# Value units of the memory two at a time, three K/V units in the first attention round, and a new order of some VectorE and TensorE work

## What was changed

`kv(n)` joins two V units into a step `v_pair` where both are due; the first attention round takes three units instead of two. In `v_pair` the memory rows are the stationary operand as before, but both ring buffers move behind it: 16 matmuls of 256 columns for two units, one full PSUM bank, one copy by ScalarE. The other changes: the three operations on `PI` are spread between projection steps of VectorE, and TensorE's `impulse` steps stand behind the last projection; `toeplitz()` stands behind all attention rounds; the sums of squares all use bank 7, with fitting waits; in the cross-attention VectorE normalises a head ahead of the next two queries.

```diff
@@ -81,7 +81,16 @@
     def kv(n):
-        return [("kv", left.pop(0)) for _ in range(n)]
+        out = []
+        while n:
+            if n > 1 and KV_UNITS[left[0]][0] == "V" and left[0] % 2 == 0:
+                out.append(("v_pair", left.pop(0)))
+                left.pop(0)
+                n -= 2
+            else:
+                out.append(("kv", left.pop(0)))
+                n -= 1
+        return out
     s = [("squares", 0), ("u", 0), ("rstd", 0), ("squares", 1)] + kv(2) + [("u", 1), ("squares", 2), ("rstd", 1)] + kv(2) + [("u", 2), ("rstd", 2)]
@@ -89,7 +98,7 @@
         s += [("scores", i)] if i < NT else []
-        s += kv(2 if i < NT else 1) + ([("values", i - 1)] if i else [])
+        s += kv(3 if i == 0 else 2 if i < NT else 1) + ([("values", i - 1)] if i else [])
         more = 4 if i >= INPUTS_FROM else 0
@@ -114,7 +123,7 @@
     for x in SCHEDULE:
-        s += {"kv": lambda: [KV_UNITS[x[1]]], "project": lambda: [("in", y) for y in INPUTS[HELD:]], "out_b": lambda: [("out", k) for k in range(4, 8)],
+        s += {"kv": lambda: [KV_UNITS[x[1]]], "v_pair": lambda: [KV_UNITS[x[1]], KV_UNITS[x[1] + 1]], "project": lambda: [("in", y) for y in INPUTS[HELD:]], "out_b": lambda: [("out", k) for k in range(4, 8)],
               "gate": lambda: [("glu", 0), ("glu", 1)] + [("out", k) for k in range(4)]}.get(x[0], list)()
@@ -324,7 +333,7 @@
             kv_ld[l] = [sem(f"x{l}_{x}_loaded") for x in ("keys", "values")]
-            cv[l] = Events(sem(f"x{l}_vec"), ["q0", "q1", "kb", "q2", "q3", "mx0", "q4", "q5", "rc0", "nm0", "mx1", "q6", "q7", "rc1", "nm1", "vb",
+            cv[l] = Events(sem(f"x{l}_vec"), ["q0", "q1", "kb", "q2", "q3", "mx0", "rc0", "nm0", "q4", "q5", "mx1", "rc1", "nm1", "q6", "vb", "q7",
                                               "mx2", "rc2", "nm2", "mxB", "mx3", "rcB", "rc3", "nm3", "obB"])
@@ -515,9 +524,6 @@
             do(dv.tensor_tensor(PR[:], PR[:], T3[:], ALU.subtract))
-            do(dv.tensor_tensor(PI[:], pw(AR, 0), ch(BBI), ALU.mult))
-            do(dv.tensor_tensor(T3[:], pw(AI, 0), ch(BBR), ALU.mult))
-            mark["P"] = do(dv.tensor_tensor(PI[:], PI[:], T3[:], ALU.add))
             for t in range(4):
@@ -547,12 +553,14 @@
             ev(dv.tensor_tensor(QR[:, 0, :], PS[:, 0, 0:TAIL], tail, ALU.mult), "kr")
+            do(dv.tensor_tensor(PI[:], pw(AR, 0), ch(BBI), ALU.mult))
             dv.wait_ge(w_used, NTH["in", "v"] + 1)
...
             ev(dv.tensor_tensor(KB[:, 0:TAIL], QR[:, 0, :], COS[:], ALU.mult), "kc")
+            do(dv.tensor_tensor(T3[:], pw(AI, 0), ch(BBR), ALU.mult))
             q_scaled(0)
@@ -560,6 +568,7 @@
             ev(dv.tensor_tensor(KB[:, AHEAD_T:TAIL], KB[:, AHEAD_T:TAIL], PASTK[:], ALU.add), "kp")
+            mark["P"] = do(dv.tensor_tensor(PI[:], PI[:], T3[:], ALU.add))
             for j in range(4):
@@ -634,9 +643,8 @@
                     half_rotation(64, i - 1)
-                if i == 3:
-                    toeplitz()
-
...
+            toeplitz()
             for quarter in range(4):
@@ -716,12 +724,12 @@
                     largest(h, PS[0:AW - h0, 5 + h % 2, 0:NMEM], NX[0:AW - h0, h % 2, :])
+                    normalised(h)
                     if h < 2:
                         query(2 * h + 4)
+                        if h == 1:
+                            blend(1, "vb")
                         query(2 * h + 5)
-                    normalised(h)
-                    if h == 1:
-                        blend(1, "vb")
                 largest("B", PS[:, 0, 0:NMEM], NX[:, 2, :])
@@ -866,6 +874,7 @@
                     pe.wait_ge(mem_ld, 16)
+                if n == 1:
                     pe.wait_ge(xrs, 1)
@@ -882,6 +891,20 @@
+            def v_pair(n):
...
+                b = 6 + n // 2 % 2
+                pe.wait_ge(kv_copy, n - 2 if KV_UNITS[n - 1][0] == "V" or b == 7 else n - 1)
+                first, second = weights(KV_UNITS[n]), weights(KV_UNITS[n + 1])
+                slot = (taken[0] - 2) % RING
+                assert slot < RING - 1
+                both = W[:, slot:slot + 2, :]
+                for m in range(2):
+                    for k in range(KT):
+                        mm = pe.matmul(PS[:, b, m * NMEM:(m + 1) * NMEM].rearrange("p (u c) -> p u c", u=2), MR[:, k, m * P:(m + 1) * P],
+                                       both[:, :, k * P:(k + 1) * P], start=k == 0, stop=k == KT - 1, skip_group_check=True)
+                mm.then_inc(w_used, 2)
@@ -927,10 +950,8 @@
                         if c:
-                            pe.wait_ge(kv_copy, c + 1)
-                        if c == 2:
-                            pe.wait_ge(xrs, 2)
-                        pe.matmul(PS[:, 6 + c % 2, 0:PCH[c].stop - s0], ONES[:], ACC[:, c % 2, 0:PCH[c].stop - s0], start=True, stop=True).then_inc(xtot, 1)
+                            pe.wait_ge(kv_copy, 2 * c)
+                        pe.matmul(PS[:, 7, 0:PCH[c].stop - s0], ONES[:], ACC[:, c % 2, 0:PCH[c].stop - s0], start=True, stop=True).then_inc(xtot, 1)
@@ -942,23 +963,22 @@
                         pe.wait_ge(attn_ld, 16 * 7)
-                        pe.wait_ge(xrs, 6)
+                        pe.wait_ge(kv_copy, KV_FIRST)
                         rotate("Rk", 6, TAIL, 0, ["kr"])
...
                         pe.wait_ge(*pv.at("vp"))
-                        pe.wait_ge(kv_copy, KV_FIRST)
+                        pe.wait_ge(xrs, 6)
                         for m in range(4):
...
                         mm.then_inc(*pp.next("Vt"))
-                    if x in ("q0", "q1"):
-                        impulse(int(x[1]))
                     if x == "q1":
                         rotate("Rq0", 6, ROW, 1, ["qr0", "ks"])
-                    if x == "q2":
-                        pe.wait_ge(vb_copy, 1)
-                        rotate("Rq1", 7, ROW, 0, ["qr1"])
-                        impulse_turned()
+                pe.wait_ge(vb_copy, 1)
+                impulse(0)
+                impulse(1)
+                rotate("Rq1", 7, ROW, 0, ["qr1"])
                 rotate("Rq2", 6, ROW, 1, ["qr2", "qs0"])
+                impulse_turned()
                 rotate("Rq3", 7, ROW, 0, ["qr3", "qs1"])
@@ -1077,7 +1097,7 @@
-            steps = {"kv": kv_unit, "u": inputs_u, "project": project, "transpose": transposes, "scores": scores, "turned": turned,
+            steps = {"kv": kv_unit, "v_pair": v_pair, "u": inputs_u, "project": project, "transpose": transposes, "scores": scores, "turned": turned,
                      "values": values, "inputs": block_inputs, "within": within, "read": read_out, "to_features": to_features, "out_b": out_b, "gate": gate}
@@ -1423,6 +1443,23 @@
+            def v_pair(n):
...
+                j, (_, l, c) = n // 2, KV_UNITS[n]
+                if l == 1:
+                    if j >= 3:
+                        act.wait_ge(kv_out[j % 3], 16 * (j // 3))
+                    pair, out = KVS[:, j % 3, :].rearrange("p (m c) -> p m c", m=2), kv_out[j % 3]
+                else:
+                    if c == 0:
+                        act.wait_ge(tm_out, 16 * CK)
+                        act.wait_ge(par_vec, mark["K"])
+                    pair, out = V0[:].rearrange("p (m c) -> p m c", m=2)[:, :, c * P:(c + 2) * P], kv0_out
+                act.wait_ge(w_used, NTH[KV_UNITS[n + 1]] + 1)
+                act.activation(pair, PS[:, 6 + j % 2, :].rearrange("p (m c) -> p m c", m=2), ACT.Copy).then_inc(kv_copy, 2)
+                act.wait_ge(kv_copy, n + 2)
+                act.dma_start(a["memkv"][2 * l + 1].rearrange("p (m c) -> p m c", m=2)[:, :, c * P:(c + 2) * P], pair).then_inc(out, 16)
...
             def squares(c):
@@ -1438,7 +1475,7 @@
                 act.wait_ge(xtot, c + 1)
-                act.activation(RS[:, PCH[c]], PS[:, 6 + c % 2, 0:cols], ACT.Ln, bias=EPSC[:], scale=1.0 / D).then_inc(xrs, 1)
+                act.activation(RS[:, PCH[c]], PS[:, 7, 0:cols], ACT.Ln, bias=EPSC[:], scale=1.0 / D).then_inc(xrs, 1)
                 act.wait_ge(xrs, 2 * c + 1)
@@ -1510,7 +1547,7 @@
-            steps = {"squares": squares, "rstd": rstd, "kv": kv_unit, "project": u_out, "transpose": transposed, "scores": exps, "turned": turned,
+            steps = {"squares": squares, "rstd": rstd, "kv": kv_unit, "v_pair": v_pair, "project": u_out, "transpose": transposed, "scores": exps, "turned": turned,
                      "values": values, "inputs": block_inputs, "read": read_out, "to_features": gelu_of_y, "gate": gate}
```

## The program it belongs to

```python
kv = jnp.einsum('bmd,lde->lbme', mem_prompt, xattn_wkv)      # 256 memory rows, both layers
mem_k_p, mem_v_p = kv[..., :D_MODEL], kv[..., D_MODEL:]
h = rms_norm(x, p['norm_mix'][layer])
# layer 0: two mixers side by side
proj = h @ p['w_in_even'][e]                                 # u | q | k | v
y_a = s5_mixer(u, ...)                                       # diagonal state space, scan over 1024 positions
y_b = swa_attention(q, k, v, past_k, past_v, sinks, start)   # chunk band
x = x + jnp.concatenate([y_a, y_b], -1) @ p['w_out_even'][e]
# layer 1: short gated convolution instead; then in both layers
x = x + cross_attention(rms_norm(x), mem_k[layer], mem_v[layer], wq, wo)
x = x + conv_ffn(rms_norm(x), ...)                           # width-3 convolution, SiLU
```

## Baseline

| what | us |
|---|---|
| time, three runs | 681.8, 698.82, 699.61 (median 698.82) |
| the profiled execution: its own time, and its span | 683.47, 681.6 |
| spans of the eight cores in it | 669.2 to 681.6 |
| PE / DVE / ACT / POOL busy | 648.6 (95%) / 335.9 (49%) / 118.4 (17%) / 108.2 (16%) |
| PE busy in 80 to 100, 160 to 180, 180 to 200 (of 20.0 each) | 16.06, 16.54, 16.75 |
| granted TensorE clock in those three | 1.00, 0.98, 0.77 |
| scratch_tm<-KR, eight transfers: POOL then waits | 36.2 |
| TMR<-scratch_tm on its way | 159.73 to 174.10 |
| DVE's first work on the scan (L580); its last (SMALL, L659) | 182.53; 233.9 |
| PE ends the last matmuls ahead of `read_out` | 250.3 |

### Profiler output for the unedited kernel

The page is one execution under the profiler, slowest core; times in us unless marked ns, Lnnn a source line. Parts: engine busy times, 40 slices in busy tenths (PEclk is TensorE's granted clock), DMA queues, the critical chain, the costliest instruction groups (busy, mean ns, idle before and its releaser), DMA issues.

```text
span 681.6 us, 12561 instructions; the slowest of 8 cores (669.2 to 681.6 us)
## 1 busy us (share of the span) xinstructions
PE 648.6 (95%) x5170; PEld 593.7 (87%) x5170; DVE 335.9 (49%) x980; ACT 118.4 (17%) x360; POOL 108.2 (16%) x121
## 2 busy tenths in 40 slices
PE   4999979999699999999999999999999999999997
PEld 2566758788588999979999999999999799999996
DVE  1899993563699600442433333453343344334444
ACT  1141001433210104120211111110011221111112
POOL 2586502205691000001000000000000010000000
PEclk9999999999799999999999999999999999999999
DMA  9980567998336996738988888888897278888982
GB/s 256 306 238 10 156 200 191 133 231 222 143 83 193 287 304 224 257 124 251 329 275 288 284 279 289 274 256 281 288 287 238 70 266 281 283 299 288 296 303 87
DMA packets 48376, 159.30 MB, mean 234 GB/s; under 512 B 6464, under 2 KB 12112, under 8 KB 47184
## 3 DMA queue, kind: packets, MB, share of 16 engines
q1 hardware_dynamic: 39312, 136.26, 62.8%
q0 software_dynamic: 3280, 15.29, 9.5%
q10 hardware_dynamic: 5728, 6.95, 3.1%
HBM read 150.05 MB, written 9.35 MB: 234 GB/s over the span
## 4 chain that ended last, share of the span: by engine, by line
PE 70%; DVE 15%; issue 7%; DMA 4%; POOL 2%; ACT 1%; SPq 0%; POOLq 0%; ACTq 0%; DVEq 0%
PE PS L835 39%; PE PS L843 18%; PE PS L881 5%; DMA WU<-in_w 2%; DMA TMR<-scratch_tm 2%; PE PS L858 2%; DVE PR L371 1%; DVE X L677 1%; DVE XG L683 1%; PE PS L1156 1%; PE PS L1118 1%; DVE UJ L430 1%; POOL UG L1323 1%; DVE ERP L375 1%; DVE KVB L693 1%
## 5 line engine op out<-in xcount | busy, mean ns | idle before, releaser
L835 PE MATMUL PS<-XG,W 128*128 128x136 f32 (+3 forms) x2048 | 248.2, 278 | 2.4 <-DVE XG L683 2.3
L835 PEld LDWEIGHTS PS<-XG,W 128*128 128x128 f32 x2048 | 241.3, 189 | 4.3 <-DVE XG L683 3.4
L843 PE MATMUL PS<-HID,W 128*128 128x136 f32 (+2 forms) x768 | 95.3, 277 | 0.0
L843 PEld LDWEIGHTS PS<-HID,W 128*128 128x128 f32 x768 | 91.2, 189 | 0.0
L757 DVE TENSOR_TENSOR G<-PS,RSTD 128x106 f32<-128x106 f32 (+1 forms) x44 | 11.7, 267 | 128.1 <-PE PS L835 122.8
L924 PE MATMUL PS<-XC,WU 128*128 128x384 f32 (+1 forms) x192 | 60.8, 476 | 9.4 <-DMA XC<-in_ctx 9.4
L924 PEld LDWEIGHTS PS<-XC,WU 128*128 128x128 f32 x192 | 37.4, 196 | 31.4 <-DVE WU L367 9.4
L881 PEld LDWEIGHTS PS<-W,MR 128*128 128x128 f32 x512 | 59.3, 195 | 2.2 <-issue 2.1
L881 PE MATMUL PS<-W,MR 128*128 128x128 f32 x512 | 60.1, 279 | 0.0
L835 PE MATMUL PS<-MR,W 128*128 128x256 f32 x256 | 58.0, 383 | 0.7 <-issue 0.7
L835 PEld LDWEIGHTS PS<-MR,W 128*128 128x128 f32 x256 | 47.8, 190 | 10.0 <-issue 3.1
(11 more groups left out here) (294 smaller groups left out, 688.1 us busy)
## 6 DMA issues: line engine op xcount, KB each, us to landing
W<-in_w SPq DMA_DIRECT2D x244, 512.0 KB, 5.4
KVB<-in_smemkv POOLq DMA_DIRECT2D x4, 1024.0 KB, 9.4
XC<-in_ctx SPq DMA_DIRECT2D x4, 768.0 KB, 16.9
scratch_uj<-UJ ACTq DMA_DIRECT2D x4, 532.0 KB, 4.9
UG<-scratch_uj POOLq DMA_DIRECT2D x8, 266.0 KB, 16.7
WU<-in_w SPq DMA_DIRECT2D x4, 512.0 KB, 13.6
out_memkv<-KVS ACTq DMA_DIRECT2D x8, 256.0 KB, 10.0
TMR<-scratch_tm POOLq DMA_DIRECT2D x1, 2048.0 KB, 14.3
```

Source lines behind the costliest of these rows:

```text
L835: mm = pe.matmul(out, w[:, k * P:(k + 1) * P], rhs(k), start=k == 0, stop=k == KT - 1)
L843: mm = pe.matmul(acc(o, h), w[:, o * P:(o + 1) * P], x, start=first and o % 3 == 0, stop=closes is not None, skip_group_check=True)
```

## On the chip

Change in run time: -1.6%.

| | us |
|---|---|
| before | 680.7 to 699.6, median 690.3 of 4 |
| after | 669.6 to 671.3, median 670.2 of 4 |
| after over before | 0.984, 95% interval 0.981 to 0.987 |
| profiled execution after: its own time, its span | 669.63, 667.8 |

The change takes 1.6%, some 11 us. It was to take 17.

What follows compares the result with a forecast made beforehand. TensorE, busy for 95% of the span, was taken to bound the kernel. The terms 1.8 + 5.0 + 9.6 + 0.5, about 17 us off 683, gave 667 us, range 659 to 684.

Steps and rivals of the forecast that it cites:

- The stop at the scaled keys: First layer: TensorE's 3.94 us wait and the slow projection block behind it go, 5.5 us; perhaps 0.5 comes back.
- The stop at the TMR copy: First layer, ahead of the last attention round: the 6.63 us wait and about 3 us of slow stretch go, 9.6.
- The pairs: Value units: seven pairs, each costing what two K units cost, give back 14 x 0.13, about 1.8 us.
- The order in cross-attention: Cross-attention: the new order gives 1 us at most, entered in the sum as 0.5.
- The scan: VectorE's scan, starting some 9 us earlier, still ends before TensorE reads it, with about 8 us of slack.
- The rival of a kernel slowed to 690 us: scratch_tm writes taking twice 36.2 us: TMR 28 us later, scan misses read-out by some 23, 690 us; any slowdown 0.04.

Runs made afterwards that it cites:

- the projection part alone: The kernel before with only the PI operations spread, impulse behind the last projection and sums of squares in bank 7: 672.0 to 673.1 us.

## Review

### Why the prediction was wrong in size and right in direction

The measured gain is 11 us (681 to 670), and most of it comes from one part: VectorE's three operations on `PI`, 2.3 us each, no longer stand ahead of the scaled keys, so TensorE no longer waits 3.9 us for them and its next block takes 2.07 us and not 3.74. With that part alone, which also moves the `impulse` steps and the sums of squares, the kernel took 672.0 to 673.1 us.

- **The stop at the scaled keys was to give 5.0 us.** Right in its mechanism, and too small. The wait of 2.2 to 3.9 us stood on all eight cores and is gone from all. The first scores start 5.8 us earlier in the mean, and with that part alone the mean span of a core fell by 5.9 us, the kernel's time by about 8. Why the slowest core gained more than the mean is only in part known: with that part alone the longest stop for the TMR copy was 2.3 us in the one trace, not 6.6.
- **The stop at the TMR copy was to give 9.6 us, 6.6 of wait and 3 of lower clock.** This is the step that failed. The size was right for core 6, which the profile's page showed: with the copy moved alone, that core's way from the first scores to the end of the read-out shrank by 9.5 us, from 134.7 to 125.2. But the metric is the slowest of eight, and only two cores had a stop of over 1 us there (6.6 and 2.0 us). On core 6 GpSimd waited 36.2 us for the writes of the matrix, and VectorE could copy it only at 174.1 us; on core 4 the wait was 24.5 us, and the matrix was there when VectorE came to it at 160.0. With the copy moved alone, the kernel took 679.8 us against 680.3 to 681.8, and the mean over the cores did not move (674.4 us both times, with a standard error of 0.6). Cores 0 and 3, at 679.6 and 678.7 us, stood right behind core 6 because of a wait for weights at 314 us (2.5 and 2.6 us, with slowed matmuls behind it). The spans of all cores were in the profile and allowed at most 2 us for a cure of core 6 alone.
- **The pairs were to give 1.8 us.** The mechanism is right: a pair takes 7.17 us against 7.41, which is 1.7 us over seven pairs. Some 1 us reaches the output projection, as a wait for ScalarE grew from 0.36 to 0.83 us, and a wait for weights of up to 2.5 us behind the read-out takes it back; alone the pairs left the kernel at 680.3 us. The Trainium skill, "FP8 and Floating Point Precision", section TensorE Precision Notes, says that true FP32 takes four passes through the array. No counter here shows the passes. A pair moves as many columns as two single units, and the rows lie only 0.24 us apart.
- **The order in cross-attention was to give 1 us at most, 0.5 in the sum.** Too small. Two waits of 0.9 us and a few shorter ones went; a core without other delays saves 3.0 us (424.0 to 421.0 from the read-out on). With that order alone the kernel took 676.7 us in one execution, and the mean span fell by 3.5. Some 1 us of the saving stands in no line of waits.
- **The scan was to stay ahead of the read-out with some 8 us of slack.** Right that it stays ahead: on core 2 it ended at 227.1 and was read from 239.2, 12 us later. The 8 us came from a wrong reading: TensorE read the scan from 254.9 us before the change, not from 250.3. The slack was 21 us then; TensorE came 17 us earlier on core 6 and the scan ended 8 us earlier. The rival of a kernel slowed to 690 us by writes that take twice as long was met by no run.
- **A wait that the change does not touch was not in the sum at all.** Two loads of 1 MB meet the weights at 300 to 312 us. After the change, on four of eight cores TensorE waits 1.4 to 2.5 us for weights there, and on the one with the longest wait the next matmuls run at reduced clock (granted 0.91 from 300 to 320 us). With the loads issued where the transfers are idle, the wait is gone, all cores take 661.4 to 663.2 us in the profiled execution and the kernel 664.9; two other executions took 666.8 and 669.4. The Trainium skill, "DMA: Bandwidth & Descriptors", section SWDGE vs HWDGE vs iDMA, says that the two kinds of queue, GpSimd's software queue and the hardware queues, are served in turns inside each DMA engine. The trace agrees as far as it goes: from 285 to 312 us on the slowest core the queue of the loads moved 2.10 MB beside 3.09 MB of the weights' queue; the turns themselves it doesn't show.
- **The sum also began at one execution's number,** 683, where three others took 680.3 to 681.8.

That 667 us were forecast and 670 measured is in part luck. The 9.6 us that hardly came were made up for in part by the two terms that were too small, 5.0 us where that part alone gave about 8, and 0.5 where the new order alone gave about 4.

### What to carry to other kernels

Where the time is that of the slowest core, list each stop on every core first. A stop on all of them is worth about its length or more: here 5.6 us of wait and slow block (core 6) gave 5.9 us in the mean and about 8 in the metric. A stop on the slowest core alone is worth at most the distance to the next core. And look for stretches without transfers before moving a large load: two loads of 1 MB cost TensorE waits at both places where they met dense weight traffic, and none, in the execution with a trace, where the weight ring was full and its transfers stood still.

### What the runs showed of the hardware

A matrix that comes back from device memory by the same transfers of the same program was there by 160.0 us on one core and at 174.1 on another; the wait for its writes took 24.5 us on the first and 36.2 on the second, its 2 MB load 14.2 and 14.3.

A wait of TensorE is at times followed by a lower clock, and its length alone doesn't decide. After 3.94 us the next block took 3.74 us and not 2.07, at a granted clock of 0.59 over 4.2 us; after 2.46 us the next 32 records took 5.67 us and not 3.93. The two lines below are a wait of 3.04 us (core 1 of the kernel with the projection part alone) with a granted clock of 1.00 and no slowing behind it, and one of 1.79 us (core 5 of the kernel with the whole change) with 5.44 us and not 3.81 behind it, at 0.70 from 243.4 to 249 us:

```profile
306.74 4.00 PE L858 MATMUL PS<-XO,W 128*128 128x138 f32 x32 [3.04 <-DMA W<-in_w]
```

```profile
243.40 5.44 PE L890 MATMUL PS<-W,MR 128*128 128x128 f32 x32 [1.79 <-DMA W<-in_w]
```

The values 0.59, 0.70 and 0.91 lie between the two levels of 1.2 and 2.4 GHz, so part of each stretch ran at the lower one. The Trainium skill, "TensorE: Matmul & The Clock Gate", Part 1, says that activity releases the throttle; the rows agree, since core 2 is back at 1.00 from 320 us on, after busy matmuls.
